# Samples' attention products in four groups of 32 output rows instead of two of 64, with one PSUM bank, one group of loads and one wait moved

### What does this kernel compute?

```python
def nsa_sample(q, kc, vc, ks, vs, kw, vw, pool_ck, pool_cv, pool_sk, pool_sv, win_k, win_v, page_table, pe, w1, w2):
    ...
    kcc = compress(history(pool_ck, kc), pe[0], w1[0], w2[0])
    vcc = compress(history(pool_cv, vc), pe[1], w1[1], w2[1])
    o_cmp, p = cmp_attention(q, kcc, vcc, pos)              # 127 compressed keys
    idx, ok = select_blocks(p, pos, n_slc)                  # the 16 best blocks of 64 keys, by the compressed scores
    ...
    o_slc = selected_attention(q, k_sel, v_sel, pos, kpos, ok)
    ...
    o_win = window_attention(q, kw_all, vw_all, pos, past - wb + jnp.arange(wb + t))   # the last 512 keys
    return o_cmp, o_slc, o_win, kw_all[:, -keep:], vw_all[:, -keep:]
```

### Which lines change?

Every score product of a pair has 32 query columns and 32 output rows of its own, and no longer adds to that of the other group. The weighing is done for each sequence and group apart, 128 columns each, all in columns 0 to 127 of bank 7, so that one copy of 128 columns and one transpose follow instead of 256 and two. The first sequence's compressed values go to bank 7 instead of bank 5, the recent keys' fresh scores to bank 4 instead of bank 7, and the window scores no longer wait for the copy of the compressed values (`vc0`). GpSimd issues the loads of the window's keys and values before it waits for `cv0` instead of after. The last products wait for four pages at a time, on four semaphores, instead of for all.

```diff
+            rows_of = [[slice(64 * b + 32 * g, 64 * b + 32 * g + 32) for g in range(2)] for b in range(2)]
+            q_of = [[qb[:, b, g, 32 * g:32 * g + 32] for g in range(2)] for b in range(2)]
...
                 def values(b):
 
                     pe.wait_ge(XA.sem, XA.at(f"h{2 + b}", r))
+                    if b == 0 and prev:
+                        pe.wait_ge(XD.sem, XD.at("ov", r - 1))
+                    bank, at = ((7, 0), (5, 256))[b]
                     for g in range(4):
-                        mm = pe.matmul(ps[0:NCMP, 5, b * 256 + g * 64:b * 256 + g * 64 + 64], hid_s[b][:, g * 128:g * 128 + NCMP],
+                        mm = pe.matmul(ps[0:NCMP, bank, at + g * 64:at + g * 64 + 64], hid_s[b][:, g * 128:g * 128 + NCMP],
                                        w2[:, 1, :], start=True, stop=True)
...
                     for g in range(2):
                         for b in range(2):
-                            pe.matmul(ps[64 * b:64 * b + 64, t, :].rearrange("p (pg n) -> p pg n", pg=4), qb[:, b, g, :],
-                                      pages[b][:, 4 * t:4 * t + 4, g, :], start=g == 0, stop=g == 1)
+                            pe.matmul(ps[rows_of[b][g], t, :].rearrange("p (pg n) -> p pg n", pg=4), q_of[b][g],
+                                      pages[b][:, 4 * t:4 * t + 4, g, :], start=True, stop=True)
                 for b in range(2):
                     for g in range(2):
-                        mm = pe.matmul(ps[64 * b:64 * b + 64, 4, 0:32], qb[:, b, g, :], big[:, KS + g, SEQ:T],
-                                       start=g == 0, stop=g == 1)
+                        pe.matmul(ps[rows_of[b][g], 4, 0:32], q_of[b][g], big[:, KS + g, SEQ:T], start=True, stop=True)
+                        mm = pe.matmul(ps[rows_of[b][g], 4, 32:64], q_of[b][g], big[:, KW + g, SEQ:T], start=True, stop=True)
                     mm.then_inc(XP.sem, 1)
                 pe.wait_ge(win_in, 96 * (1 + r))
-                if prev:
-                    pe.wait_ge(XD.sem, XD.at("ov", r - 1))
-                pe.wait_ge(XD.sem, XD.at("vc0", r))
                 for g in range(2):
                     for b in range(2):
-                        pe.matmul(ps[64 * b:64 * b + 64, 5, :], qb[:, b, g, :], win_k[:, b, g, :], start=g == 0, stop=g == 1)
...
+                        mm = pe.matmul(ps[rows_of[b][g], 5, :], q_of[b][g], win_k[:, b, g, :], start=True, stop=True)
                 mm.then_inc(XP.sem, 1)
...
-                for b in range(2):
-                    pe.matmul(out[b], pt_c[0:NCMP, mine[b]], vcc[0:NCMP, b, :], start=True, stop=False)
...
+                def weigh(probs, n, values, start=False, stop=False):
+
+                    for b, g in seqs:
+                        mm = pe.matmul(ps[rows_of[b][g], 7, 0:128], probs[0:n, rows_of[b][g]], values(b)[0:n, half[g]], start=start, stop=stop)
+                    return mm
+
+                weigh(pt_c, NCMP, lambda b: vcc[:, b, :], start=True)
                 for t in range(4):
...
+                    weigh(pt_w[t], 128, lambda b: big[:, 12 + 2 * b + t // 2, (t % 2) * 256:(t % 2) * 256 + 256])
+                weigh(pt_fs, 32, lambda b: fresh_v[:, 0, :])
+                weigh(pt_fw, 32, lambda b: fresh_v[:, 1, :])
                 pe.wait_ge(slot_in[2], 256 * (2 + 2 * r))
-                pe.wait_ge(slot_in[3], 384 * r + 384)
-                pe.wait_ge(half_in, 128 * r + 128)
-                for t in range(16):
-                    for b in range(2):
-                        mm = pe.matmul(out[b], pt_s[t][:, mine[b]], slots[:, 2 + b, t * 256:(t + 1) * 256],
-                                       start=False, stop=t == 15)
...
+                for t in (0, 1, 2, 3, 8, 9, 10, 11, 4, 5, 6, 7, 12, 13, 14, 15):
+                    if t % 4 == 0:
+                        pe.wait_ge((half_in, half_in_late, slot_in[3], slot_in_late)[t // 4],
+                                   320 * r + 320 if t == 8 else 64 * r + 64)
+                    mm = weigh(pt_s[t], 128, lambda b: slots[:, 2 + b, t * 256:(t + 1) * 256], stop=t == 15)
+                mm.then_inc(XP.sem, 1)
 
                 pe.wait_ge(XD.sem, XD.at("pv", r))
-                for g in range(2):
-                    mm = pe.transpose(ps[:, 7, 256 + g * 128:384 + g * 128], sc_w[:, g * 128:(g + 1) * 128], K["ident"])
-                mm.then_inc(XP.sem, 1)
+                pe.transpose(ps[:, 7, 256:384], sc_w[:, 0:128], K["ident"]).then_inc(XP.sem, 1)
...
                 load_pages(po, "cmp_v", 3, page_numbers(po, r, 1))
-                pages = page_numbers(po, r, 0)
-                po.wait_ge(XP.sem, XP.at("cv0", r))
-                po.sem_inc(turn_v, 1)
                 for b in range(2):
                     po.dma_start(win_k[:, b, :, :], A["win_k"][bass.ds(r * 2 + b, 1), :, :, :].rearrange("a p g n -> (a p) g n")).then_inc(win_in, 16)
...
+                pages = page_numbers(po, r, 0)
+                po.wait_ge(XP.sem, XP.at("cv0", r))
+                po.sem_inc(turn_v, 1)
                 load_pages(po, "slc_v", 2, pages)
...
-                load_pages(po, "slc_v", 3, pages, NPG // 2)
+                load_pages(po, "slc_v", 3, pages[0:4], NPG // 2)
+                load_pages(po, "slc_v", 3, pages[4:8], NPG // 2 + 4, landed=slot_in_late)
```

More of the change, by code:

```diff
@@ L500, in build @@
         XP = Steps(sem("smp_pe"), ["ck0", "ck1", "k20", "k21", "sc", "cv0", "J", "v20", "ss0", "ss1", "ws", "cv1",
-                                   "tc", "ts0", "ts1", "tw", "ts2", "ts3", "v21", "pv0", "pv1", "po"])
+                                   "tc", "ts0", "ts1", "tw", "ts2", "ts3", "v21", "pv1", "po"])
         XD = Steps(sem("smp_dve"), ["pre0", "pre1", "kc0", "kc1", "cmx", "crc", "cp", "pre2", "pj", "im", "sc1", "sc2",
@@ L510, in build @@
         smp_zero = sem("smp_zero")
-        half_in = sem("half_in")
+        half_in, half_in_late, slot_in_late = sem("half_in"), sem("half_in_late"), sem("slot_in_late")
         x_whole, w1_hi, w1_lo = sem("x_whole"), sem("w1_hi"), sem("w1_lo")
@@ L555, in key_pages @@
             after("cv1")
-            load_pages(sp, "slc_v", 3, pages, landed=half_in)
+            load_pages(sp, "slc_v", 3, pages[0:4], landed=half_in)
+            load_pages(sp, "slc_v", 3, pages[4:8], 4, landed=half_in_late)
             if not last:
@@ L790, in pair @@
                     for g in range(2):
-                        mm = pe.matmul(ps[64 * b:64 * b + 64, 6, 0:NCMP], qb[:, b, g, :], kcc[:, b, g, 0:NCMP], start=g == 0, stop=g == 1)
+                        mm = pe.matmul(ps[rows_of[b][g], 6, 0:NCMP], q_of[b][g], kcc[:, b, g, 0:NCMP], start=True, stop=True)
                 mm.then_inc(XP.sem, 1)
@@ L814, in pair @@
                         for b in range(2):
-                            pe.matmul(ps[64 * b:64 * b + 64, t, :].rearrange("p (pg n) -> p pg n", pg=4), qb[:, b, g, :],
-                                      pages[b][:, 4 * t:4 * t + 4, g, :], start=g == 0, stop=g == 1)
+                            pe.matmul(ps[rows_of[b][g], t, :].rearrange("p (pg n) -> p pg n", pg=4), q_of[b][g],
+                                      pages[b][:, 4 * t:4 * t + 4, g, :], start=True, stop=True)
                 for b in range(2):
                     for g in range(2):
-                        mm = pe.matmul(ps[64 * b:64 * b + 64, 4, 0:32], qb[:, b, g, :], big[:, KS + g, SEQ:T],
-                                       start=g == 0, stop=g == 1)
+                        pe.matmul(ps[rows_of[b][g], 4, 0:32], q_of[b][g], big[:, KS + g, SEQ:T], start=True, stop=True)
+                        mm = pe.matmul(ps[rows_of[b][g], 4, 32:64], q_of[b][g], big[:, KW + g, SEQ:T], start=True, stop=True)
                     mm.then_inc(XP.sem, 1)
                 pe.wait_ge(win_in, 96 * (1 + r))
-                if prev:
-                    pe.wait_ge(XD.sem, XD.at("ov", r - 1))
-                pe.wait_ge(XD.sem, XD.at("vc0", r))
                 for g in range(2):
                     for b in range(2):
-                        pe.matmul(ps[64 * b:64 * b + 64, 5, :], qb[:, b, g, :], win_k[:, b, g, :], start=g == 0, stop=g == 1)
-                for b in range(2):
-                    p0 = slice(64 * b, 64 * b + 64)
-                    for g in range(2):
-                        mm = pe.matmul(ps[p0, 7, 256:288], qb[:, b, g, :], big[:, KW + g, SEQ:T], start=g == 0, stop=g == 1)
+                        mm = pe.matmul(ps[rows_of[b][g], 5, :], q_of[b][g], win_k[:, b, g, :], start=True, stop=True)
                 mm.then_inc(XP.sem, 1)
@@ L859, in pair @@
                 pe.wait_ge(XD.sem, XD.at("vc1", r))
-                out = [ps[64 * b:64 * b + 64, 7, 0:256] for b in range(2)]
-                mine = [slice(64 * b, 64 * b + 64) for b in range(2)]
-                for b in range(2):
-                    pe.matmul(out[b], pt_c[0:NCMP, mine[b]], vcc[0:NCMP, b, :], start=True, stop=False)
-                for t in range(4):
-                    for b in range(2):
```

(32 more changed lines are left out.)

### What did one profiled run look like?

The page is one execution under the profiler, slowest core; times in us unless marked ns, Lnnn a source line. Parts: engine busy times, 40 slices in busy tenths (PEclk is TensorE's granted clock), DMA queues, the critical chain, the costliest instruction groups (busy, mean ns, idle before and its releaser), DMA issues.

```text
span 1870.6 us, 34969 instructions
## 1 busy us (share of the span) xinstructions
PE 1768.9 (95%) x13058; PEld 1589.3 (85%) x13058; DVE 1022.8 (55%) x1536; ACT 694.5 (37%) x1271; POOL 402.6 (22%) x644
## 2 busy tenths in 40 slices
PE   8999998999999998998888899898979999999997
PEld 8999888999999998997555667575669899999997
DVE  3366577544443546325888664655646754454445
ACT  3222124333332223232777644443443433333213
POOL 0006235000000223002000444444516200000114
PEclk9999789999999999998999999998999999999999
DMA  6221121222222223224000287867742222222222
GB/s 260 90 68 57 35 109 60 102 90 85 83 90 88 89 66 135 90 76 134 1 1 1 92 294 234 281 202 258 255 137 89 74 82 86 90 90 88 86 85 77
DMA packets 90930, 206.24 MB, mean 110 GB/s; under 512 B 13354, under 2 KB 52811, under 8 KB 90067
## 3 DMA queue, kind: packets, MB, share of 16 engines
q1 hardware_dynamic: 73026, 145.00, 23.7%
q0 software_dynamic: 16800, 54.76, 8.6%
q10 hardware_dynamic: 1008, 5.16, 0.7%
HBM read 188.10 MB, written 16.76 MB: 110 GB/s over the span
## 4 chain that ended last, share of the span: by engine, by line
PE 81%; DVE 11%; issue 3%; ACT 2%; DMA 2%; POOL 0%; SPq 0%; DVEq 0%; ACTq 0%; POOLq 0%
PE ps L1424 54%; PE ps L1439 5%; PE ps L764 3%; PE ps L765 3%; PE ps L767 2%; PE ps L876 2%; PE ps L768 2%; PE ps L696 2%; PE ps L710 1%; DVE rest L1133 1%; DVE piece_parts L1954 1%; DVE slots L2179 1%; DMA slots<-in_slc_v 1%; PE ps L686 1%; DVE x_parts L2187 1%
## 5 line engine op out<-in xcount | busy, mean ns | idle before, releaser
L1424 PE MATMUL ps<-x_parts,piece_parts 128*128 128x272 f32 x5952 | 759.5, 290 | 8.4 <-DVE x_parts L1968 7.9
L1424 PEld LDWEIGHTS ps<-x_parts,piece_parts 128*128 128x128 f32 x5952 | 754.3, 190 | 11.6 <-DVE piece_parts L1954 7.9
L1954 DVE TENSOR_TENSOR piece_parts<-ring,piece_parts 128x1024 fp32r<-128x1024 f32 (+1 forms) x200 | 256.1, 1286 | 242.1 <-ACT piece_parts L1722 237.7
L1722 ACT ACTIVATE piece_parts<-ring 128x1024 fp32r<-128x1024 f32 (+1 forms) x200 | 205.7, 1032 | 159.0 <-DMA ring<-in_w_down 99.1
L1424 PE MATMUL ps<-big_parts,piece_parts 128*128 128x272 f32 x1568 | 251.6, 293 | 6.4 <-DVE big_parts L1288 6.4
L1424 PEld LDWEIGHTS ps<-big_parts,piece_parts 128*128 128x128 f32 x1568 | 220.0, 192 | 8.5 <-issue 8.1
L986 ACT ACTIVATE chunk_hi<-slots 128x512 fp32r<-128x512 f32 x128 | 78.8, 628 | 155.3 <-PE ps L767 155.3
L1172 DVE TENSOR_TENSOR slots_low<-slots,chunk_hi 128x512 fp32r<-128x512 f32 x128 | 86.3, 690 | 69.3 <-ACT chunk_hi L986 68.9
L1424 PE MATMUL ps<-hidden_parts,piece_parts 128*128 128x272 f32 x592 | 122.1, 288 | 0.0
L764 PE MATMUL ps<-chunk_hi,x_parts 128*128 128x512 f32 x256 | 104.1, 407 | 2.9 <-ACT chunk_hi L986 2.8
L2429 POOL COPY slots<-slots 128x2 f32 (+1 forms) x44 | 9.3, 212 | 447.2 <-ACT slots L1913 446.9
(11 more groups left out here) (324 smaller groups left out, 2347.2 us busy)
## 6 DMA issues: line engine op xcount, KB each, us to landing
ring<-in_w_up SPq DMA_DIRECT2D x88, 512.0 KB, 3.5
ring<-in_w_in SPq DMA_DIRECT2D x48, 512.0 KB, 3.5
ring<-in_w_down SPq DMA_DIRECT2D x32, 512.0 KB, 3.5
slots<-in_cmp_k SPq DMA_DIRECT2D x128, 128.0 KB, 4.5
slots<-in_cmp_v POOLq DMA_DIRECT2D x128, 128.0 KB, 2.5
slots<-in_slc_k SPq DMA_DIRECT2D x128, 128.0 KB, 3.2
slots<-in_slc_v POOLq DMA_DIRECT2D x96, 128.0 KB, 4.4
ring<-in_w_out SPq DMA_DIRECT2D x16, 512.0 KB, 3.5
```

Source lines behind the costliest of these rows:

```text
L1424: mm = pe.matmul(ps[:, 2 * psum_set + h, 0:HT], split[slot][w_part][:, k * 128:(k + 1) * 128], rhs(k)[v_part][:, TOK[h]], start=start and ...
L1722: act.activation(split[s][0][:, 0:size], raw[s][:, 0:size], ACT.Copy).then_inc(w_hi, 1)
L1954: ve.tensor_tensor(split[s][1][:, 0:size], raw[s][:, 0:size], as_f32(split[s][0][:, 0:size]), ALU.subtract).then_inc(w_lo, 1)
```

### What were the times without the change?

| what | value |
|---|---|
| median of 3 runs | 1873.73 us (1870.28 to 1876.12) |
| the profiled execution's own time | 1872.11 us |
| its span in the trace | 1870.6 us |
| mean granted TensorE clock | 0.973 of full |
| PE busy | 1768.9 us, 95% |
| DVE busy | 1022.8 us, 55% |
| ACT busy | 694.5 us, 37% |
| chain that ended last | PE 81%, DVE 11%, issue 3%, ACT 2%, DMA 2% |
| the four pairs | 83.40, 82.20, 84.70, 82.10 us |

### What was expected?

At each pair's end the last landing pages set the start of TensorE's selected products; in the middle VectorE's ranking and addition bound it. 17.6 us (end) plus 4 us (middle), put as 21 us, gave 1853 us; range 1843 to 1866, 8 in 10.

### Faster or slower?

The edit saved 1.3% of the run time.

The changed kernel takes 1847.1 us (median of 4 runs, 1846.06 to 1849.84) against 1872.01 us before: the ratio is 0.9867, 95% interval 0.985 to 0.9883, thus faster by 1.2 to 1.5%. The profiled execution's span went from 1870.6 to 1848.3 us, 22.3 us.

What follows compares the result with a forecast made beforehand.

Steps and rivals of the forecast that it cites:

- case for a slower kernel: Last products and weighing: 32-row groups run one after another, 26 us lost in four pairs despite quarters, 1900 us; slower 0.03.
- the strongest way to slower: Last products: 32-row groups run one after another, 13.7 us instead of 7.1 us; 1900 us; any slower result 0.03.
- The term for the end: End of each pair: earlier start and shorter selected products gain 4 us, smaller copy and transpose 0.4 us; 17.6 us in all.
- The 0.4 us a pair for the smaller copy and transpose: End of each pair: one smaller copy and one transpose save 0.4 us beyond the 4 us from the selected products.
- The term for the middle: Middle of pairs: window scores moved ahead, at most 1.7 us a pair, less clock loss; second pair's wait 2.5 us; some 4 us.
- part goes back: Middle of pairs: the next products meet a slow clock after idle time, returning part of at most 1.7 us a pair.
- the forecast's 1.7 us: Middle of each pair: window scores go before VectorE's addition instead of behind it, gaining at most 1.7 us.
- The forecast of 2.5 us: Second pair's middle: losing the wait for the window's values gains about 2.5 us.

### Why was the prediction right, and where a term was mis-sized?

**The main cause.** The gain of 24.9 us (1872.01 to 1847.1 us) is made at the end of each pair, between the fourth compression (the last, of the second sequence's cached values) and the final transpose: the four ends together went from 77.2 to 55.0 us, while the rest of the pairs changed by 0.4 us in all. It takes two parts of the change together: the weighing in 32 output rows, and the wait for the last pages in quarters. With both taken back and all else kept, the kernel took 1873.07 us, 1.0007 of the kernel before (0.9994 to 1.002), and the ends 77.3 us.

**Each part alone gives much less than half, both together all.** With narrow products and one wait the ends took 71.7 us, 5.6 us less than before; with quarters and wide products 70.7 us, 6.5 us less; with both 22.2 us less. In kernel time this was 1863.6 and 1865.0 us against 1847.1 us, which is 0.54% and 0.48% below the kernel before against 1.33% for both. So the two together are worth more than their sum in the kernel times too, but by less than at the ends, and only just beyond the uncertainty of these ratios. Some of the difference lies outside the ends: in the two traces with one part alone the first pair's start, which neither part touches, was 1.7 us shorter than before. The narrow products alone only bring TensorE to the pages sooner: it then waits for them for 17.2 us in the four pairs (6.5 us before), and behind the wait the granted clock is 0.55 to 0.72 in the mean, so that products of 3.9 us at the full clock take 5.1 to 6.5 us. The quarters alone find TensorE late: its own wide products over the window and the compressed values end when the first pages have landed or are about to, 0.3 us of waiting is left, and 7.1 us of wide products follow. Only a TensorE that is early and may begin with the first pages uses both. The prediction had both effects in one term, and priced the quarters alone only in its case for a slower kernel (3 us a pair); it is the experiments that show what each is worth.

**Four groups of 32 rows run side by side.** The prediction left this open; the strongest way to slower was that they run one after another (1900 us). A float32 product is two records of the trace. Sixteen records of 512 columns took 3.65 us in groups of 64 rows and 1.92 us in groups of 32, at full clock; in the first pair the 16 steps over the selected values took 7.13 us in 64 records of 256 columns and 2 x 1.95 us in 128 records of 128 columns. The Trainium skill, "TensorEngine Tiling (Array Packing)", section Performance Considerations, states that 32 stationary columns allow fourfold column tiling where 64 allow twofold; the trace agrees, with 3.65 against 1.92 us, a factor of 1.9.

**The term for the end was too small.** It was put at 17.6 us and measured 22.2 us, with the right mechanism. Its pieces were nearly right in the first pair: the selected products were to begin at about 1127 us and began at 1126.9 us, two to eight of the 16 steps were to be left behind the last wait and eight were, and the products were put at 3.5 to 4.5 us and took 3.9 us. What was short is the 4 us a pair that the prediction made of them. Behind the fourth compressions the selected products began after 33.3 us in sum, against 44.9 us before, 2.9 us earlier a pair; from their start to the final transpose it was 21.7 us against 32.4 us, 2.7 us a pair. Together this is 5.6 us a pair, since the wait for pages left only 4.3 us of idle time in the four pairs. The 0.4 us a pair for the smaller copy and transpose were too much: TensorE's wait for that copy went from 2.2 to 1.7 us in the four pairs, 0.1 us a pair. At the full clock the term would have been larger still, by an estimate of some 3 us, since the selected products took 5.4 and 5.6 us in the second and the fourth pair, at mean clocks of 0.68 and 0.65, where 3.9 us were enough in the first.

**The term for the middle was wrong.** The middle is the time from the sum over the heads, with which the ranking of the blocks begins, to the end of the fourth compression. About 4 us were forecast there: at most 1.7 us a pair because the window scores no longer stand between VectorE's addition and the next compression, less something for the clock, and 2.5 us for the second pair's wait for the window's values. Measured was a loss of 0.7 us. The step that failed is the size of "part goes back": all of it went back. TensorE has its scores done early, waits idle for VectorE's ranking (17.7 us in the four pairs), and then runs the fourth compression at 0.88, 0.88, 0.87 and 0.79 of the full clock (1.00, 0.98, 1.00 and 0.94 before). In the first pair it started 1.7 us earlier and took 12.9 us instead of 11.5 us. With 20 filler products in that wait, which nobody reads, the clock stayed at 1.00 in the first pair, the compression took 11.5 us and the first pair's middle 25.4 us instead of 26.9 us. With the score products wide again, so that TensorE was busier in the wait, the clock was 1.00 in the fourth compression of all four pairs. The middles of the first, third and fourth pair were then 1.4 to 1.7 us shorter than before the change: the forecast's 1.7 us are there when the clock does not take them back. The second pair's, with its further 2.5 us, was 0.5 us longer. That kernel was no faster (1849.1 us): its middles took 103.6 us instead of 108.4 us, its ends 58.9 us instead of 55.0 us. The Trainium skill, "TensorE: Matmul & The Clock Gate", Part 1, describes the clock as halved after idle time and full again after busy time; the trace agrees: with narrow products and one wait, products that take 3.9 us at the full clock took 6.52 us at a mean granted clock of 0.55 behind 4.53 us of idle time.

**The waits that were taken away, and the length of the scores, cost nothing.** With the score products wide again the kernel took 1849.1 us, and with the window's loads late again 1844.3 us, both, as ratios to the kernel before (0.9876 and 0.9853), within the interval of the changed kernel (0.985 to 0.9883). The second pair's wait for the window's values, 3.1 us in the kernel before, stood in front of products that had to wait for VectorE's addition anyway: with the loads late that pair's middle took 26.90 us, with the loads early 26.82 us. The forecast of 2.5 us for it read the wait without asking what ended next.

**The sum.** 17.6 + 4 us were forecast, put as 21 us; 22.2 - 0.7 and 1.1 us at the start of the pairs make the 22.6 us by which the last pair's final transpose moved against the first pair's begin in the two traces. The medians differ by 24.9 us; the traced execution of the changed kernel was the slowest of its four (1849.84 us). That the sum came close is partly luck: the end was 4.6 us better than forecast and the middle 4.7 us worse. So 1847.1 us lies in the range of 1843 to 1866 us.

**What stays open.** Why the ends took 51.6 us with late window loads and 55.0 us with early ones is not settled; the kernel times do not tell the two apart. With late loads the clock was full during the selected products of all four pairs, with early loads in two of them; each kernel was traced once, so this may be chance. Nor is it settled why the first pair's first pages came later with the wide score products.

### What carries over to other kernels?

Where an engine ends on data that arrive in pieces, waiting piece by piece and making the engine's own work before them shorter were worth more here together than the sum of the two: ask what each leaves as the next bound. A wait that a trace shows is only worth removing if nothing else ends at the same place; here 17 us of waiting were moved about without a change of the time. Products that are made faster beside another engine's chain buy idle time, and on TensorE this was paid back here in clock by what came next.

### What did the runs show of the hardware that was not expected?

Behind idle time the lower clock took back most of what an earlier start had given: the fourth compression of the first pair began 1.7 us earlier and ended 0.3 us earlier. 128 records of the selected products took 6.52 us at a mean granted clock of 0.55 behind 4.53 us of idle time (narrow products, one wait), 5.37 us at 0.68 behind 2.15 us (the changed kernel's second pair), and 2 x 1.95 us at 1.00 with 0.87 us of idle time between the halves (its first pair). And work that nobody reads cost nothing: with 20 filler products in the first pair and 10 in each of the others the kernel took 1845.0 us, against 1847.1 us without them, and the intervals overlap.
